# Moving the squares of x, GpSimd's loads and the last diagonal matrices in a decoder layer

## What was changed

In `dve_lru` the four squares of x for the tile three ahead no longer stand at the end of an iteration, but between the evictions and the last scan (in iteration 0, between the gate multiplies too); the last scan moves behind the second tap eviction. The scaling of the owned x (`dve_hT`) for tile 12 moves behind two gate multiplies. On PE the sum of squares goes ahead of the second projection, and the first gate matmul ahead of the second taps and of the K/V projection. GpSimd issues the load of x first, then multiplies u, then copies the tap halo. The matrices for channel group 2 are built in the last tile by GpSimd (16) and VectorE (15), those of group 3 by ScalarE (31 copies of half an identity, scaled), in columns of w_in whose use is over; WQ and h2T get other places in the same buffer. The first w_in load has a semaphore for each half.

```diff
...
@@ -109,7 +110,7 @@
         XT = RX[:, :].rearrange("p (k n) -> p k n", k=8)
         DJ0 = XTB[2][:, 0:3968].rearrange("p (k n) -> p k n", k=31)
         DJ1 = XTB[0][:, 0:3968].rearrange("p (k n) -> p k n", k=31)
-        DJ23 = WS0[:, 0:7936].rearrange("p (k n) -> p k n", k=62)
+        DJ = lambda j, k: WIN[:, k // 4, (j - 2) * 512 + (k % 4) * 128:(j - 2) * 512 + (k % 4) * 128 + 128]
         WOUT = WS1[:, :].rearrange("p (k n) -> p k n", k=8)
         cvb = TMP[:, 0:1640].rearrange("p (j n) -> p j n", j=4)
         sqb = TMP[:, 1640:3280].rearrange("p (j n) -> p j n", j=4)
...
@@ -119,8 +120,8 @@
         cvs = TMPF[:, 3280:4920].rearrange("p (j n) -> p j n", j=4)
         rsn = XTB[1].bitcast(F32)[:, 1640:2050]
 
-        h2T = [WS0[:, 8192 + 3280 * i:11472 + 3280 * i].rearrange("p (k n) -> p k n", k=8) for i in range(2)]
-        WQ = WS0[:, 0:8192].rearrange("p (k n) -> p k n", k=8)
+        h2T = [WIN[:, :, 1024 + 410 * i:1434 + 410 * i] for i in range(2)]
+        WQ = WIN[:, :, 0:1024]
         WO = WS2[:, 0:8192].rearrange("p (k n) -> p k n", k=8)
         qT = [XTB[1 + i][:, 0:3280].rearrange("p (k n) -> p k n", k=8) for i in range(2)]
         pb = XTB[0][:, 0:4096].rearrange("p (b h m) -> p b h m", b=4, h=4)
...
@@ -331,7 +332,6 @@
         def pe_lru(h):
             h.wait_ge(s_con, 4)
             pe_ss(h, 0)
-            h.wait_ge(d_win0, 32)
             h.wait_ge(s_wgA, 4)
             h.wait_ge(s_wgD, 4)
             pe_Z(h, 0, 0)
...
@@ -388,17 +388,17 @@
                     mm(h, RB("ssm", 0)[:, 0:256], [(ones1[:], xsqm[:, k, :]) for k in range(8)]).then_inc(s_ssm, 1)
                 if KV(t, 0) is not None:
                     pe_kv(h, KV(t, 0))
+                pe_ss(h, RS_AT(t)[0])
                 pe_Z(h, n, 1)
-                pe_ss(h, RS_AT(t)[0])
                 pe_Z(h, n, 2)
                 for r in RS_AT(t)[1:]:
                     pe_ss(h, r)
                 pe_C(h, n, 0)
                 pe_Z(h, n, 3)
+                pe_G(h, n, 0)
+                pe_C(h, n, 1)
                 if KV(t, 1) is not None:
                     pe_kv(h, KV(t, 1))
-                pe_C(h, n, 1)
-                pe_G(h, n, 0)
                 if n == OWN0:
                     for j in range(4):
                         pe_gate(h, n, j)
...
@@ -449,6 +449,12 @@
                             h.wait_ge(s_cin, q - 1)
                         h.activation(out=thb[q % 2][:, 0:W], in_=RB("cb", q)[:, 0:W], func=AF.Tanh,
                                      scale=0.5).then_inc(s_tb, 1)
+                    if t == NT - 1:
+                        if j == 0:
+                            h.wait_ge(s_gm, 20)
+                            h.wait_ge(s_idh, 1)
+                        for k in range(8 * j, min(8 * j + 8, 31)):
+                            h.activation(out=DG(3, k), in_=idh, func=AF.Copy, scale=P("ccw", k * 4 + 3)).then_inc(s_dgA, 1)
                 e = KV(t, 0)
                 if e is not None:
                     h.wait_ge(s_kv, e + 1)
...
@@ -597,6 +603,10 @@
                     dve_st(h, t, 3)
                     dve_scan(h, t - 1, 3)
                     dve_cin(h, t, 2)
+                    if n == NT:
+                        for k in range(16, 31):
+                            h.tensor_scalar(out=DG(2, k), in0=identf[:], scalar1=P("ccw", k * 4 + 2), scalar2=0.5,
+                                            op0=ALU.mult, op1=ALU.mult).then_inc(s_dgD, 1)
                     dve_cin(h, t, 3)
                     if n < NT:
                         dve_zx(h, n, 0)
...
@@ -613,35 +623,49 @@
                         for i in range(4):
                             dve_xsq(h, t + 3, i)
                     continue
+                dve_st(h, t, 0)
+                if t == 0:
+                    dve_xsq(h, 1, 0)
+                    dve_xsq(h, 1, 1)
+                dve_st(h, t, 1)
+                if t == 0:
+                    dve_xsq(h, 1, 2)
+                    dve_xsq(h, 1, 3)
                 if n == OWN0:
                     dve_hT(h, n)
-                dve_st(h, t, 0)
-                dve_st(h, t, 1)
                 dve_scan(h, t - 1, 0)
                 if t > 2:
                     dve_zx(h, n, 0)
                 dve_st(h, t, 2)
                 dve_scan(h, t - 1, 1)
                 dve_st(h, t, 3)
-                if t in (0, 2):
-                    for i in range(4):
-                        dve_xsq(h, 1 if t == 0 else 4, i)
                 if t <= 2:
+                    if t == 2:
+                        for i in range(4):
+                            dve_xsq(h, 4, i)
                     dve_zx(h, n, 0)
                 dve_zx(h, n, 1)
                 dve_scan(h, t - 1, 2)
+                nx = t + 2 if t < 2 else t + 3
+                if n < OWN0:
+                    dve_xsq(h, nx, 0)
                 dve_zx(h, n, 2)
                 dve_lx(h, n, 0)
+                if n < OWN0:
+                    dve_xsq(h, nx, 1)
+                dve_zx(h, n, 3)
+                if n < OWN0:
+                    dve_xsq(h, nx, 2)
+                    dve_xsq(h, nx, 3)
+                dve_lx(h, n, 1)
                 dve_scan(h, t - 1, 3)
-                dve_zx(h, n, 3)
                 if KV(t, 1) is not None:
                     dve_kv(h, KV(t, 1))
-                dve_lx(h, n, 1)
-                for i in range(4):
-                    dve_xsq(h, t + 2 if t < 2 else t + 3, i)
                 if n == OWN0:
                     for j in range(4):
                         dve_gc(h, n, j)
+                    for i in range(4):
+                        dve_xsq(h, nx, i)
                 if t == 2:
                     h.wait_ge(d_mem, 16)
                     h.tensor_tensor(out=xsqm[:, :, :], in0=mT0[:, :, :], in1=mT0[:, :, :], op=ALU.mult).then_inc(s_xsm, 1)
...
@@ -682,13 +706,15 @@
         def pool_lru(h):
             for t in range(NT):
                 W = TW[t]
+                if t + 3 < NT and not own(t):
+                    pool_xload(h, t + 3)
+                if t > 0:
+                    pool_u(h, t - 1)
                 if t + 1 < NT:
                     h.wait_ge(s_zx, 4 * t + 4)
                     if t >= 1:
                         h.wait_ge(s_c, 4 * (t - 1) + 4)
                     h.tensor_copy(out=zx[(t + 1) % 2][:, :, 0:3], in_=zx[t % 2][:, :, W:W + 3]).then_inc(s_zh, 1)
-                if t + 3 < NT and not own(t):
-                    pool_xload(h, t + 3)
                 if t in (1, 2):
                     load_k(h, WK, 0, t - 1, d_wk)
                 if t in (3, 4):
...
@@ -697,8 +723,9 @@
                     load_w(h, WIN, w_in, 512, 512, 512, d_win1)
                 if t == 6:
                     load_w(h, WIN, w_in, 1024, 1024, 1024, d_win1)
-                if t > 0:
-                    pool_u(h, t - 1)
+                if t == NT - 1:
+                    h.wait_ge(s_z, NG)
+                    pool_diag(h, 2, range(0, 16))
                 for j in range(4):
                     h.wait_ge(s_a, 4 * t + j + 1)
                     if t > 0:
...
@@ -715,7 +742,7 @@
 
         TU = 410
         BOFF, BCNT = (0, 104, 206, 308), (104, 102, 102, 102)
-        DG = lambda j, k: (DJ0 if j == 0 else DJ1)[:, k, :] if j < 2 else DJ23[:, (j - 2) * 31 + k, :]
+        DG = lambda j, k: (DJ0 if j == 0 else DJ1)[:, k, :] if j < 2 else DJ(j, k)
 
 
         def nrm_src(n, m):
...
@@ -779,9 +806,11 @@
                         h.wait_ge(s_cin, 20)
                     if j < 2:
                         h.wait_ge(s_dgP, 31 * (j + 1))
+                    elif j == 2:
+                        h.wait_ge(s_dgP, 78)
+                        h.wait_ge(s_dgD, 15)
                     else:
-                        h.wait_ge(s_dgP, 62 + 16 * (j - 1))
-                        h.wait_ge(s_dgD, 15 * (j - 1))
+                        h.wait_ge(s_dgA, 31)
                     if j == 0:
                         h.wait_ge(s_zx, NG)
                         h.wait_ge(s_gc, 20)
...
@@ -1326,9 +1355,11 @@
             h.activation(out=sm[:, S_TMP + 4:S_TMP + 8], in_=sm[:, S_TMP + 4:S_TMP + 8], func=AF.Exp,
                          scale=-1.0).then_inc(s_sue, 1)
             h.wait_ge(d_pv, 16)
-            h.wait_ge(d_win0, 32)
-            for k in range(4):
+            h.wait_ge(d_win0, 16)
+            for k in range(3):
                 h.activation(out=WIN[:, k, 0:512], in_=WIN[:, k, 0:512], func=AF.Copy, scale=P("g1", k)).then_inc(s_wgA, 1)
+            h.wait_ge(d_win0b, 16)
+            h.activation(out=WIN[:, 4, 0:512], in_=WIN[:, 4, 0:512], func=AF.Copy, scale=P("g1", 4)).then_inc(s_wgA, 1)
             act_lru(h)
             for v in range(5):
                 act_cv(h, v)
...
@@ -1349,6 +1380,8 @@
             h.wait_ge(s_con, 1)
             h.tensor_scalar(out=ident[:], in0=iot[:], scalar1=0.0, scalar2=None, op0=ALU.is_equal).then_inc(s_id, 1)
```

(26 more changed lines are left out.)

## What the kernel has to compute

```python
h = rms_norm(x, mix_norm_g[l])                       # x (2, 8192, 1024)
z = h @ w_in[l]                                      # (.., 2048)
lru_x, lru_gate, conf_a, conf_b = jnp.split(z, [512, 1024, 1536], axis=-1)
lru_x = causal_dwconv(lru_x, lru_conv_w[l], lru_conv_b[l])          # 4 taps
# rg_lru: r, i = sigmoid(block-diagonal matmuls of lru_x);
#   log_a = -8 r softplus(-lam); a = exp(log_a)
#   u = sqrt(-expm1(2 log_a)) * (i * lru_x);  h_t = a_t h_(t-1) + u_t
y_lru = rg_lru(lru_x, ...) * gelu(lru_gate)
c = conf_a * sigmoid(conf_b)
c = causal_dwconv(c, conf_conv_w[l], conf_conv_b[l])                # 31 taps
c = silu(layer_norm(c, conf_ln_g[l], conf_ln_b[l]))
x = x + jnp.concatenate([y_lru, c], axis=-1) @ w_out[l]
# then x = x + attention(x, mem); x = x + ffn(x); rms_norm
```

## Baseline

| | |
|---|---|
| time, median of 3 runs | 1524.99 us (1524.21 to 1528.11) |
| the profiled execution's own time | 1528.23 us |
| its span on the slowest core, 3 | 1526.7 us (cores: 1517.5 to 1526.7) |
| busy over the span: PE, VectorE (DVE), ScalarE (ACT), GpSimd (POOL) | 83%, 61%, 42%, 23% |
| 170 to 210 us: PE, DVE, ACT, POOL busy of 40 us | 27.9, 29.1, 21.7, 15.1 us, clock 0.80 |
| 410 to 450 us: the same | 38.0, 32.3, 27.3, 13.5 us, clock 1.00 |
| the squares of x in two tiles that follow each other begin at | 216.57 and 246.57 us |
| squares of x, line 489, 68 of them | 120.2 us busy, 1825 ns each |

### Its profile

One profiled execution on the slowest core, in us unless ns is written; L12 is line 12 of the kernel. 1 busy time (PEld: TensorE's weight loads), 2 busy tenths in 40 slices (PEclk: granted clock), 3 DMA queues, 4 the chain that ended last, 5 costly groups with the idle time before them and its releaser, 6 DMA issues.

```text
span 1526.7 us, 21867 instructions; the slowest of 8 cores (1517.5 to 1526.7 us)
## 1 busy us (share of the span) xinstructions
PE 1270.0 (83%) x6760; PEld 656.5 (43%) x6760; DVE 924.1 (61%) x1476; ACT 639.1 (42%) x1089; POOL 346.7 (23%) x427
## 2 busy tenths in 40 slices
PE   3667657765999979998888988899999999999875
PEld 1222223322444435554545554455555555555432
DVE  4567786777777662344355754665665666656565
ACT  1545745554665533443365553322222222222553
POOL 2434543342326570000043452000000000000000
PEclk9878877887999999999999998999999999999988
DMA  9454554131020037003300054005013050500025
GB/s 125 58 83 63 69 80 72 27 46 23 3 44 1 1 70 207 1 1 56 56 1 2 1 84 78 6 1 84 0 22 63 1 83 1 79 5 1 0 89 132
DMA packets 54447, 69.46 MB, mean 45 GB/s; under 512 B 1856, under 2 KB 44992, under 8 KB 54336
## 3 DMA queue, kind: packets, MB, share of 16 engines
q0 software_dynamic: 43552, 51.12, 22.8%
q1 hardware_dynamic: 10784, 16.95, 4.2%
HBM read 110.80 MB, written 8.39 MB: 78 GB/s over the span
## 4 chain that ended last, share of the span: by engine, by line
PE 67%; DVE 12%; issue 9%; ACT 6%; POOL 3%; DMA 3%; DVEq 0%; ACTq 0%; POOLq 0%
PE ps L179 65%; DVE RX L489 2%; DVE mx L1063 2%; DMA WS<-w_in 1%; DVE XTB L533 1%; DVE RX L762 1%; DMA WS<-w_q 1%; ACT KVR L1235 1%; DVE WS L1270 1%; POOL WS L1436 1%; ACT RX L429 1%; PE ps L288 1%; PE ps L292 1%; ACT RX L434 1%; DVE RX L516 1%
## 5 line engine op out<-in xcount | busy, mean ns | idle before, releaser
L179 PE MATMUL ps<-WS,XTB 128*128 128x410 bf16 x1270 | 246.0, 340 | 50.2 <-DVE WS L1270 31.9
L179 PE MATMUL ps<-WS 128*128 128x410 bf16 (+1 forms) x1398 | 262.1, 342 | 19.0 <-DMA WS<-w_q 5.7
L179 PE MATMUL ps<-XTB,WS 128*128 128x416 bf16 (+2 forms) x1024 | 228.1, 374 | 12.1 <-DVE WS L557 7.2
L1230 ACT ACTIVATE KVR<-ps,pvs 128x410 f32<-128x410 f32 x120 | 83.3, 694 | 310.7 <-PE ps L179 310.7
L179 PEld LDWEIGHTS ps<-WS 128*128 128x128 bf16 x1398 | 137.4, 99 | 133.6 <-issue 30.2
L179 PEld LDWEIGHTS ps<-WS,XTB 128*128 128x128 bf16 x1270 | 122.1, 98 | 158.6 <-issue 67.6
L179 PE MATMUL ps<-MIXR,WS 128*128 128x410 bf16 (+2 forms) x992 | 186.1, 334 | 0.0
L179 PE MATMUL ps<-TMP 128*128 128x512 bf16 (+5 forms) x340 | 99.1, 407 | 98.0 <-DVE RX L516 94.1
L179 PE MATMUL ps<-TMP,WS 128*128 128x410 bf16 (+1 forms) x864 | 166.7, 339 | 3.9 <-DVE RX L1082 3.9
L179 PEld LDWEIGHTS ps<-XTB,WS 128*128 128x128 bf16 x1024 | 102.0, 103 | 122.8 <-issue 47.5
L1270 DVE TENSOR_TENSOR WS<-KVR,ps 128x410 bf16<-128x410 f32 x120 | 68.9, 574 | 112.2 <-ACT KVR L1235 110.0
(11 more groups left out here) (150 smaller groups left out, 1467.1 us busy)
## 6 DMA issues: line engine op xcount, KB each, us to landing
WS<-w_up POOLq DMA_DIRECT2D x24, 512.0 KB, 10.8
XTB<-xT POOLq DMA_DIRECT2D x22, 512.0 KB, 11.8
RX<-xT SPq DMA_DIRECT2D x5, 1640.0 KB, 33.3
y<-RX SPq DMA_DIRECT2D x16, 410.0 KB, 4.5
XTB<-w_down POOLq DMA_DIRECT2D x6, 1024.0 KB, 18.4
XTB<-xT POOLq DMA_DIRECT2D x10, 416.0 KB, 6.1
WS<-w_kv POOLq DMA_DIRECT2D x4, 1024.0 KB, 17.4
WS<-w_in POOLq DMA_DIRECT2D x4, 512.0 KB, 16.0
```

What stands on the lines that cost most here:

```text
L179: ins = h.matmul(out, l, r, start=(i == 0), stop=(i == len(pairs) - 1))
L1230: h.activation(out=acc[k % 4], in_=PS[k % 3][:, 2:2 + TU], func=AF.Identity, scale=P("fcw", 48 + hc), bias=P("fcb", hc)).then_inc(s_aff, 1)
```

## Measured

Faster: a run takes 2.5% less time than it did.

The changed kernel takes 1488.13 us in the median, the kernel before in the same comparison 1526.55 us. The ratio is 0.9752, with a 95% interval of 0.973 to 0.9774: 2.5% or 38 us faster, not the 90 us forecast. Each of these two medians is over four runs of which one was disturbed, with the cores of one half of the chip slow at a lower granted clock (1585.37 and 1654.35 us), and so is one run behind each of the medians 1436.03 and 1526.14 us further down; without them the four medians are 1487.89, 1524.99, 1435.06 and 1525.80 us, and every ratio leaves them out. The profiled execution took 1487.89 us, its span on core 3 is 1483.5 us against 1526.7 us before.

What follows compares the result with a forecast made beforehand. No engine full in the first twelve tiles; PE held by a chain, waiting for VectorE's gate multiply behind the squares. Tiles 83, tail 6 and start 1 sum to 90 us: forecast 1435 us, range 1403 to 1472.

Steps and rivals of the forecast that it cites:

- all four squares would run in the pause: VectorE, GpSimd's wait for the square root: four squares take about 2.6 us, mostly in idle gaps; gate multiply follows its tanh.
- PE's 8.5 us per tile: First twelve tiles: PE's wait for VectorE's gate multiply, behind four squares of x; 93.2 us over 11 tiles, nearly all removed.
- 83 us over 11 tiles: Tiles: net gain of 7.5 us per tile, after allowing for x landing, shared load queues and weight scaling.
- The rival in the forecast: Squares meet GpSimd's work or wait for x, cost 10 us; no tile shorter, copies add 6 us: 1531 us; slower, chance 0.02.
- The length of the tile: First twelve tiles: a tile of about 21 us instead of 30.
- The low clock: PE behind the long wait: eight matmuls take 3.55 us against 1.89 us; a shorter wait returns about 1 us per tile.
- The tail: PE's waits of 5.49 and 2.81 us for last diagonal matrices, slow running: about 12 us, copies take back some 6.
- The start to the first square root: Start of the kernel: a gain of 1 us.
- The fear that x would land too late: Tiles: about 21 us instead of 30 leaves x little time to land; weight loads share the queues in tiles 1 to 6.

## Afterwards

### Why the forecast had the right sign and more than twice the size

**The main cause.** The change made the kernel 38 us faster (1526.55 to 1488.13 us) because it moved the squares of x in VectorE's order: with the squares alone put back at the end of the iteration the kernel took 1520.62 us, so the move is worth 32.5 us. All the rest of the change gave 6 us without it. It gained no more because the collision with GpSimd's four products of u was moved and not removed. Before, one square per tile was held by the products, for 5.05 to 8.19 us instead of 0.68 us. After, two of the four squares ran free in the pause of the square root, 0.67 us each; the other two began after it, and the last was still held for 6.65 to 7.20 us in nine of eleven tiles. With only the products held until all four squares were done, the kernel took 1444.25 us, 44 us less.

**The step that failed.** The forecast held that all four squares would run in the pause, about 2.6 us, so that nearly all of PE's 8.5 us per tile would go. The order of the change says otherwise: the last two squares stand behind the eviction of the tile's fourth projection, and that eviction ends about 1 us after the root has ended. The run of products began 2.3 us after the root's end, before the last square was through, and PE's wait moved from the gate multiply to the eviction behind the squares: 93.2 us in total before, 26.0 and 52.2 us after. The forecast was 83 us over 11 tiles; the roots of tile 0 and tile 11 came 29.5 us closer together, 2.7 us per tile instead of 7.5.

**A second part, not seen as a cost.** GpSimd issues the loads of x ahead of its products, before as after. The change took the halo copy (and the loads of weights) out from ahead of the products, so that the products start 2.3 us after the root has ended and meet the last square. With GpSimd's whole old order put back, and VectorE's new one kept, they started 2.9 to 8.3 us after it, the squares ran free, in most tiles the scan behind them was held instead, and the kernel took 1472.19 us: the new order on GpSimd cost 15.9 us. With the loads put behind the products, an order that neither kernel has, it took 1454.5 us, 33.6 us less than the changed kernel. The forecast had looked at the loads only for whether x would arrive in time.

**The rival in the forecast** said that the squares would meet GpSimd's work in their new place and cost 10 us, so that no tile gets shorter. Its mechanism was right: a square was held as long as before. The pair took up to 7.8 us, not 10. What it had wrong is that no tile would get shorter: they became 2.7 us shorter on average. It deserved to shift the likeliest case, not only to be priced.

**What was right.** The length of the tile once the collision is gone: with the products held until VectorE has done the last scan behind the squares (and in four tiles the scaling of weights), the 11 tiles were 88.7 us shorter than before (241.7 against 330.4 us); the forecast said 83. That this kernel took 1436.03 us, one microsecond from the forecast of 1435, is in part luck: on core 3 its first square root came 13.6 us earlier than before, not 1 us, and that core's span was 101.9 us shorter (1424.8 against 1526.7 us). The low clock too: it went with PE's long wait. The granted clock from 170 to 210 us was 0.80 before and 0.78 after, and 1.00, the upper level of 2.4 GHz, in that kernel, where PE is busy 37.7 of 40 us. The 1 us per tile expected from it needs the wait to go; in the changed kernel PE's busy time fell by 0.4 us per tile. The tail: 10.5 us won in the first convolution block and 5.5 us lost ahead of it by the copies on ScalarE and the matrices on VectorE, 5 us net against 6 forecast. The start to the first square root gained 9.1 us against 1: the projection began 2.8 us earlier (26.77 against 29.58 us), and the squares of tile 1 now run between the gate multiplies of tile 0. In the six kernels of the experiments, whose start is the same, this root came at 48.0 to 52.3 us against 53.3 us in the changed kernel, so some us of this vary between executions. The fear that x would land too late did not come true: even with tiles of 18 to 21 us no engine waited for it between 60 and 370 us.

**Not only the squares.** With all four squares ahead of the products the kernel gained only 6 us more (1481.77 us). The squares were short and the scan behind them took 7.85 us instead of 1.27 us. What a run of products catches is the next VectorE instruction whose inputs all lie in SBUF, here a square or a scan. The gate multiply and the evictions, which read PSUM, kept their 0.6 to 0.7 us beside running products. The Trainium skill, "SBUF — State Buffer", section "Who interferes with whom", says that a VectorE instruction with two SBUF inputs contends with a GpSimd instruction that reads SBUF, and that the later one fully blocks. By that rule the traces agree as to which instructions suffer. They differ in two points, where the measurement decides: VectorE waited for four products in a row and not for one, and the square that was held began, by the profile, 0.58 us ahead of the first product:

```profile
132.28 6.65 DVE L495 TENSOR_TENSOR RX<-XTB 128x1024 bf16<-128x1024 bf16 x1
132.86 1.28 POOL L703 TENSOR_TENSOR RX<-RX 128x512 f32<-128x512 f32 x1
```

### What to carry to other kernels

Before moving an instruction into another engine's pause, write down when the pause ends and what the instruction still waits for there: an in-order queue holds it behind its neighbours' waits, and here half of the work came 1 us too late. When two engines share a resource, take the whole run of the other engine into account and look at which instruction comes next if yours escapes; delaying the run that is off the path was worth more (44 us for a delay of at most 0.6 us in ten of eleven iterations, 52 us for one of 1.5 to 3.3 us) than moving the victim (6 us). And an issue of a load is an instruction in somebody's order: ask what it pushes into whom.

### What the runs showed of the hardware that was not expected

A run of four GpSimd products came in two kinds. Where the products followed the issue of loads and their semaphores had long been up, they mostly took 4.9 us together, and a VectorE square or scan that had begun or wanted to begin waited for all of them: 6 to 8.7 us for a scan of 1.27 us. Where a semaphore released the first product, from the square root or from VectorE, the products took 5.5 to 6.8 us and the scan or pair of squares 1.7 to 3.4 us: VectorE got in after one product. That held in most tiles of the three kernels in which a semaphore released the products, and in the one tile of the changed kernel where the root ended just as the loads were issued (products 6.84 us, tile 20.8 us). It is no firm rule. With GpSimd's old order put back, three of eleven runs behind loads took 5.61 to 6.83 us, and VectorE got in. With the products held until the squares were done, the first run took 4.95 us although a semaphore had released it. Why most runs with their semaphores already up can't be entered stays open: no kernel changed only that. In the same way the share of the 44 us that comes from this, and the share that comes from the later start of the products, are not told apart. Two kernels bound it: with the squares free and the scan held for the whole run, only 6 us were won where the squares were moved ahead, and 16 us with GpSimd's old order. That speaks for VectorE's getting in as the larger share, but does not show it.
